# The last doubling of the first layer's S5 rotation tables split between ScalarE and VectorE

### Which function is being tuned?

```python
dt = jnp.exp(log_dt)[:, None]
mag = jnp.exp(lam_re * dt)
ab_re = mag * jnp.cos(lam_im * dt)
ab_im = mag * jnp.sin(lam_im * dt)
...
_, _, s_re, s_im = lax.associative_scan(_s5_combine, (a_re, a_im, bu_re, bu_im), axis=1)
```

### What was edited?

After the doubling with n = 64 VectorE writes minus the sine to `t14` and signals. ScalarE then copies columns 0..127 of each tile, scaled by the cosine, into columns 128..255, two tiles (four copies) at a time, at its places u = 13, 14, 15 and 16. VectorE waits for that pair's signal and adds the sine part in four fused operations of 128x128, where it had six operations of 128x256 (two tiles each).

```diff
@@ -726,6 +728,16 @@
                                    accum_out=rs[:, 0, h, 0:1]).then_inc(p_exp, 1)
                     act.activation(sc[:, h % 2, P:3 * P], bank[6 + h % 2][:, P:3 * P], ACT.Exp, bias=mx[:, 0, h, 1:2],
                                    accum_out=rs[:, 0, h, 1:2]).then_inc(p_exp, 1)
+
+                def scale_tables(pair):
+
+                    if pair == 0:
+                        act.wait_ge(s5_half, 1)
+                    for t in range(2 * pair, 2 * pair + 2):
+                        for rot in (rot_c, rot_s):
+                            ins = act.activation(rot[:, t, SEQ // 2:], rot[:, t, 0:SEQ // 2], ACT.Copy,
+                                                 scale=s5p[:, 18, t:t + 1])
+                    ins.then_inc(s5_scaled, 1)
 
                 def take_p(h):
                     act.wait_ge(p_turned, NH * l + h + 1)
@@ -821,6 +833,8 @@
                         row_exp(3)
                     if u == 14:
                         take_p(2)
+                    if l == 0 and 13 <= u <= 16:
+                        scale_tables(u - 13)
                     if u == 15:
                         gates(2)
                         take_p(3)
@@ -1118,6 +1132,20 @@
                     step.mark(tt(pc, t14, t15, ALU.subtract))
                     step(ts(ps, t16, 2.0, None, ALU.mult))
 
+            def s5_half_done():
+
+                step.settle()
+                step(ts(t14, ps, -1.0, None, ALU.mult))
+                dve.tensor_copy(t15, pc).then_inc(s5_half, 1)
+
+            def s5_last_double(pair):
+
+                dve.wait_ge(s5_scaled, pair + 1)
+                n = SEQ // 2
+                for t in range(2 * pair, 2 * pair + 2):
+                    for rot, other, by in ((rot_c, rot_s, t14), (rot_s, rot_c, ps)):
+                        step.mark(stt(rot[:, t, n:], other[:, t, 0:n], by[:, t:t + 1], rot[:, t, n:], ALU.mult, ALU.add))
+
             class Scan:
 
 
@@ -1376,13 +1404,14 @@
                 row_norm(1)
                 if l == 0:
                     s5_double(64)
+                    s5_half_done()
                 low_of(15)
                 row_max_of(2)
                 row_norm(2)
                 row_max_of(3)
                 scan = [Scan(l, pair) for pair in range(ST // 2)]
                 if l == 0:
-                    s5_double(128, 0, 2)
+                    s5_last_double(0)
                 apply_gates(0, 0)
                 scan[0].first()
                 low_of(16)
@@ -1394,8 +1423,7 @@
                 low_of(18)
                 soft(0)
                 if l == 0:
-                    dve.wait_ge(s5_state, 1)
-                    s5_double(128, 2, 4)
+                    s5_last_double(1)
                 scan[1].first()
                 low_of(19)
                 ys_split(1, halves(bank[5]), 1.0)
@@ -1407,8 +1435,7 @@
                 low_of(21)
                 apply_gates(1, 1)
                 if l == 0:
-                    dve.wait_ge(s5_state, 2)
-                    s5_double(128, 4, 6)
+                    s5_last_double(2)
                 scan[2].first()
                 low_of(22)
                 scan[2].scans()
@@ -1417,8 +1444,7 @@
                 scan[2].last()
                 low_of(24)
                 if l == 0:
-                    dve.wait_ge(s5_state, 3)
-                    s5_double(128, 6, ST)
+                    s5_last_double(3)
                 scan[3].first()
                 scan[3].scans()
                 low_of(25)
```

More of the change, by code:

```diff
@@ L322, in build @@
         s5_state = sem("s5_state")
+        s5_half = sem("s5_half")
+        s5_scaled = sem("s5_scaled")
         s5_y = sem("s5_y")
```

### Where does the old version spend its time?

One profiled execution on the slowest core, in us unless ns is written; L12 is line 12 of the kernel. 1 busy time (PEld: TensorE's weight loads), 2 busy tenths in 40 slices (PEclk: granted clock), 3 DMA queues, 4 the chain that ended last, 5 costly groups with the idle time before them and its releaser, 6 DMA issues.

```text
span 1467.4 us, 20734 instructions
## 1 busy us (share of the span) xinstructions
PE 1439.8 (98%) x7679; PEld 1218.2 (83%) x7679; DVE 1265.2 (86%) x1542; ACT 919.9 (63%) x939; POOL 9.6 (1%) x28
## 2 busy tenths in 40 slices
PE   8999999999999999998999999999999999999998
PEld 7977778999999977877888888888888888888887
DVE  7999997866447878987889999999999999999997
ACT  6654535443445756445777777777777777777774
POOL 0000000000000000000000000000000000000000
PEclk9999999999999999999999999999999999999999
DMA  7553344565654533554999999999999999999993
GB/s 266 167 172 115 122 157 157 177 210 183 195 176 146 168 119 115 172 180 183 357 372 362 356 366 347 365 352 361 365 357 353 365 343 367 356 374 361 365 366 127
DMA packets 106308, 385.83 MB, mean 263 GB/s; under 512 B 6272, under 2 KB 48512, under 8 KB 72448
## 3 DMA queue, kind: packets, MB, share of 16 engines
q1 hardware_dynamic: 106240, 384.93, 73.1%
HBM read 383.86 MB, written 1.05 MB: 262 GB/s over the span
## 4 chain that ended last, share of the span: by engine, by line
PE 79%; DVE 6%; issue 1%; ACT 1%; POOL 0%; DVEq 0%; POOLq 0%; ACTq 0%
PE bank L1726 24%; PE bank L1728 24%; PE bank L1727 24%; DVE low L1178 1%; PE bank L2348 1%; PE bank L2273 1%; PE bank L2305 1%; PE bank L1805 1%; PE bank L1864 1%; PE bank L1986 1%; DVE bu L1155 1%; DVE low L1182 1%; PE bank L1745 0%; PE bank L1897 0%; DVE tmp L1133 0%
## 5 line engine op out<-in xcount | busy, mean ns | idle before, releaser
L564 ACT ACTIVATE high<-raw 128x2048 fp32r<-128x2048 f32 x99 | 189.8, 1917 | 270.5 <-PE bank L1728 258.7
L1182 DVE TENSOR_TENSOR low<-raw,high 128x2048 fp32r<-128x2048 f32 x132 | 302.3, 2292 | 34.1 <-ACT high L572 33.6
L1182 DVE TENSOR_TENSOR low<-raw_odd,high 128x2048 fp32r<-128x2048 f32 x131 | 299.7, 2291 | 31.0 <-ACT high L572 30.5
L1726 PE MATMUL bank<-high,hT_hi 128*128 128x512 f32 (+1 forms) x840 | 314.7, 375 | 4.2 <-DVE low L1178 3.9
L1728 PE MATMUL bank<-low,hT_hi 128*128 128x512 f32 (+1 forms) x840 | 307.7, 366 | 0.0
L1727 PE MATMUL bank<-high,hT_lo 128*128 128x512 f32 (+1 forms) x840 | 307.6, 366 | 0.0
L1178 DVE TENSOR_TENSOR low<-raw,high 128x2048 fp32r<-128x2048 f32 x99 | 226.0, 2287 | 70.4 <-ACT high L564 70.2
L572 ACT ACTIVATE high<-raw 128x2048 fp32r<-128x2048 f32 x132 | 252.3, 1914 | 33.8 <-PE bank L1728 33.8
L572 ACT ACTIVATE high<-raw_odd 128x2048 fp32r<-128x2048 f32 x131 | 250.3, 1914 | 24.7 <-PE bank L1728 24.3
L1726 PE MATMUL bank<-high,ys_hi 128*128 128x512 f32 x504 | 198.5, 394 | 0.4 <-DVE low L1182 0.4
L1727 PE MATMUL bank<-high,ys_lo 128*128 128x512 f32 x504 | 196.9, 391 | 0.0
(11 more groups left out here) (313 smaller groups left out, 1827.8 us busy)
## 6 DMA issues: line engine op xcount, KB each, us to landing
raw<-moe_w_dram SPq DMA_DIRECT2D x132, 1024.0 KB, 5.0
raw_odd<-moe_w_dram SPq DMA_DIRECT2D x132, 1024.0 KB, 5.1
raw<-w_in_dram SPq DMA_DIRECT2D x50, 1024.0 KB, 5.2
raw<-ffn_w_dram SPq DMA_DIRECT2D x33, 1024.0 KB, 5.1
raw<-w_branch_dram SPq DMA_DIRECT2D x8, 1024.0 KB, 5.0
raw<-w_out_dram SPq DMA_DIRECT2D x8, 1024.0 KB, 4.9
X<-x_dram SPq DMA_DIRECT2D x2, 512.0 KB, 4.2
out_dram<-X SPq DMA_DIRECT2D x4, 256.0 KB, 3.1
```

Source lines behind the costliest of these rows:

```text
L564: act.activation(high[:, s, :], raw[:, s, :], ACT.Copy).then_inc(hi_ready[s], 1)
L1182: tt(low[:, kind, :], (raw, raw_odd)[odd][:, kind, :], high[:, kind, :].bitcast(F32), ALU.subtract).then_inc(moe_lo[kind], 1)
L1726: pe.matmul(dst, w[0], m[0], start=start, stop=False, skip_group_check=True)
```

### What were the times without the change?

| What | Before |
|---|---|
| median of three runs | 1471.02 us |
| the profiled execution's own time | 1469.19 us |
| its span in the trace | 1467.4 us |
| TensorE busy | 1439.8 us (98%) |
| VectorE busy | 1265.2 us (86%) |
| ScalarE busy | 919.9 us (63%) |
| VectorE idle ahead of the first `soft` (L1296, 138.66 us), ended by ScalarE's L743 | 0.99 us |
| granted TensorE clock in the 2 us stretches from 196, 198, 200 and 202 us | 0.86, 0.50, 0.78, 1.00 |
| TensorE idle at 147.9 to 149.7 us, ended by VectorE's `ys_lo` (L1277) | 1.82 us |

### What did the forecast say?

VectorE and TensorE bound the kernel in turn, VectorE's list setting the pace to about 206 us; 4.7 + 1.6 + 1.2 = 7.5 us late, less 3.6 us, leaves 3.9 us: 1474.5 us, range 1471.3 to 1477.0 us.

### What happened to the run time?

Run time stayed within half a per cent, up by 0.31%.

The changed kernel takes 1474.88 us (median of 6 runs, 1473.65 to 1477.69) against 1471.04 us before (6 runs, 1469.56 to 1472.94). The ratio is 1.0031, with a 95% interval of 1.0021 to 1.0041: slower by about 0.3%. The profiled execution took 1474.10 us with a span of 1472.2 us, 4.8 us over the span before.

A forecast was written before the change was run, and what follows sets the result against it.

The forecast's parts named there:

- The late first pair: First pair's copies, behind ScalarE's unit copy and exponentials, are ready at about 121.9 us; VectorE reaches the gates 4.7 us late.
- The clock: After TensorE's stop of about 4.9 us at the gates the granted clock falls, costing TensorE about 1.6 us more.
- The logarithm: ScalarE's third set of copies stands ahead of the logarithm VectorE waited for at 138.66 us, adding another 1.2 us.
- What is given back: Each pair's doubling block on VectorE takes 1.0 us, not 2.14 us, giving 1.2 us; three later pairs return 3.6 us.
- The balance: VectorE 7.5 us late at the logarithm, less 3.6 us from later pairs, leaves 3.9 us, carried on from 206 us.
- The way to the other side: VectorE's later delay hidden, no low clock at 198 us: all 4.8 us show, 1468.5 us; faster by over 0.2%: 0.05.

### Why the prediction came out right, and where its sizes were off

The kernel became 0.3% slower (1471.04 to 1474.88 us, ratio 1.0021 to 1.0041), and 1474.5 us was predicted. The main cause is where ScalarE's first four copies (those for the first pair of table tiles) stand, not what they cost. They are the last thing in a list that first waits for TensorE to free a weight slot (its copy of a weight unit starts at 117.44 us), then runs the last exponentials (to 120.4 us). VectorE needs them at 116.4 us and waits 5.35 us; TensorE needs the gates that VectorE applies next and stops for 4.99 us instead of 0.27 us. With the same copies placed 9 us earlier on ScalarE, where it was idle, the kernel took 1468.06 us, 2.8 us less than before the change; with the first pair left whole on VectorE it took 1468.86 us.

Point by point:

- The late first pair: VectorE was to stand idle for 5.7 us and to reach the gates at 122.9 us, and TensorE to stop for 4.9 us. Measured: 5.35 us, 122.77 us and 4.99 us. The wait and its order were right, since they rested on ScalarE's list, which the change leaves alone, and on the 0.30 us that one scaled 128x128 copy took before (here 0.29 us). Two small things were off. By the forecast's own times, from 116.05 to 121.9 us, the idle time is 5.85 us and not 5.7 us. And it put at nothing the two small operations with which VectorE announces the half-built tables: they delay VectorE by 0.36 us. Behind the wait this is hidden, but with the first pair whole on VectorE TensorE waited 0.62 us for the gates instead of 0.27 us.
- The clock: the stop was to bring the low clock and cost TensorE 1.6 us. The clock did fall to 0.50 (1.2 GHz), but the term was mis-sized. It cost 2.36 us, shown by filling the stop with useless products: the clock then stayed at 1.00, the next weight copy came 2.36 us earlier, and the kernel took 1473.43 us. The 1.6 us were taken from another stop of the kernel before, of 3.22 us, behind which TensorE worked some 3.3 us at the low clock; here it worked 5 us at that level. The windows that the 1.6 us were read from add up to 1.7 us, and the product behind that stop was in truth 1.5 us longer than at full clock (6.88 us against 5.39 us).
- The logarithm: ScalarE's third set of copies, ahead of a logarithm that VectorE waits for at the start of `soft` (its step of the stick-breaking attention that adds the logarithm), was to add 1.2 us. With that set moved behind the logarithm, the time from ScalarE's copy of weight unit 17 to `soft` went from 14.97 back to the 13.83 us of before the change: the set had cost 1.14 us. By the times alone (1474.43 us) it could not have been told.
- What is given back: a pair was to give VectorE 1.2 us, with a block of 1.0 us in place of 2.14 us (which is 1.14 us, so 3.4 us for three pairs and not 3.6 us). The 0.25 us per fused operation stood on no row; they followed each other after 0.26 to 0.27 us. The first pair's block took 1.05 us, but the other three took 1.22 to 1.23 us against 2.30 or 2.31 us: in both kernels the operation behind these three reads the finished tables, and it starts only when the last operation of the block has ended. So three pairs gave back 3.25 us. That VectorE sets the pace here held well: from `soft` to `low_of(26)` (VectorE's rest of weight unit 26) it took 62.00 or 62.01 us in the changed kernel and in all four variants of it, however late they came to `soft`.
- The balance: 7.5 us late at the first `soft` and 3.9 us late at 206 us were forecast; 8.06 and 4.81 us were measured in the profile. The two mis-sized terms (the clock +0.76 us, the later pairs +0.35 us) make up the difference, less the 0.2 us or so of the rest. From there the delay is carried to the end (the spans differ by 4.8 us). The medians moved by only 3.8 us; why by less than the two profiles stays open, but the profile of the kernel before was one of its faster executions (1469.19 us, median 1471.04 us). So it is in part luck that the forecast sum of 3.9 us meets the 3.8 us of the medians: its mechanism gives 4.8 us between the two traces.
- The way to the other side (the later pairs give back everything, and TensorE no longer falls to the low clock at 198 us, behind the stop of 3.22 us) happened only in part. The fall at 198 us is gone and TensorE ran that gate product in 5.39 us where it took 6.88 us, first to last matmul, but it then waited 1.88 us for VectorE's next `low` part instead of 0.39 us, so nothing of it shows: VectorE's list, not TensorE's clock, bounds this stretch.

Two statements of the Trainium skill bear on this. By the Trainium skill (TensorE: Matmul & The Clock Gate, Part 1) the array's default is the throttled state and activity lifts it, with 1.2 and 2.4 GHz as the two levels. The traces agree: 0.50 after the stop, 1.00 once TensorE had worked again, and 1.00 from 118 to 132 us when the stop was filled. By the Trainium skill (ScalarE: Activation LUTs, What ACT_TABLE_LOAD costs) an ACTIVATE takes 186 ns plus 0.833 ns per element, plus about 93 ns for a per-partition operand, and neighbours overlap by about 93 ns. For 128 columns that gives an estimate of 386 ns each and 293 ns from start to start; the trace has a median of 390 ns (385 to 403 ns) and 290 ns, so it agrees.

### What carries over to other kernels?

Work handed to an idle engine comes when that engine's list reaches it, not when the engine has time: look at what stands ahead of the new instructions and what that waits for, and put the handed-over part ahead of the next wait of the helper. Here moving the same 1.2 us of ScalarE's work 9 us ahead turned a kernel 3.8 us slower than before into one 2.8 us faster. For a delay that is carried through several engines, measure between fixed instructions of the trace: three such stretches separated effects of 1 us that the medians, with single runs spread over 4 us, could not.

### What did the runs show of the hardware?

- The price of a stop of TensorE is not its length alone. After 4.99 us the clock was at 0.50 before work resumed and 2.36 us were lost on top. The same wait does not always bring the low clock: after the wait of about 1.9 us for `low_of(26)` the clock stayed at 1.00 in the changed kernel and fell in the profile of the kernel whose first stop was filled with useless products (0.78 and 0.79 over 208 to 216 us), and after a wait of 2.2 us at the start of the experts it stayed at 1.00 in the first and fell in the second (0.79 and 0.78 over 696 to 704 us). Part of the spread of single runs goes with this: the changed kernel's slowest run, 1477.69 us, had a mean granted clock of 0.994, and its fastest, 1473.65 us, had 0.998.
- One fused 128x128 operation on VectorE (a tensor times a per-partition value, plus a tensor) took 346 ns and followed its neighbour after 0.26 to 0.27 us, where a plain two-tensor operation of that size took 0.28 to 0.29 us and the next followed after 0.20 us. Four fused ones in place of six plain ones of twice the width about halved the block's time (2.14 to 1.05 us, 2.30 to 1.23 us), but not more.
